# Folding the input-projection chunks that run beside the HGRN levels and the SSM pairs, with GpSimd's weight sums issued in quarters

## What was changed

Chunks 7 to 10 and 15 to 18 are folded too, so that all chunks from 4 to 25 are (22 of them). From chunk 7 on, each of POOL's four sums of a chunk is issued as four instructions of a quarter (128x256) with the semaphore on the last. `weight_sums(18)` stands ahead of the floor rows; 16 and 17 take the places between the pairs' rows that the loop already had for them.

```diff
-        FOLD = (4, 5, 6, 11, 12, 13, 14, 19, 20, 21, 22, 23, 24, 25)
+        FOLD = (4, 5, 6, 7, 8, 9, 10, 11, 12, 13, 14, 15, 16, 17, 18, 19, 20, 21, 22, 23, 24, 25)
+        PIECED = tuple(c for c in FOLD if c > 6)
...
-                V.tensor_tensor(s1, b12, b11, ALU.subtract).then_inc(s["fold_ready"], 1)
+                pieces = 4 if c in PIECED else 1
+
+                def minus(out_, in0, in1):
+                    m = 8 // pieces
+                    for q in range(pieces):
+                        at = slice(q * m, (q + 1) * m)
+                        last = V.tensor_tensor(out_[:, at, :], in0[:, at, :], in1[:, at, :], ALU.subtract)
+                    return last
+
+                minus(s1, b12, b11).then_inc(s["fold_ready"], 1)
                 pool.wait_ge(s["fold_ready"], 4 * n + 1)
-                V.tensor_tensor(s2, b22, s1, ALU.subtract).then_inc(s["fold_ready"], 1)
-                V.tensor_tensor(b12, b22, b12, ALU.subtract).then_inc(s["fold_ready"], 1)
+                minus(s2, b22, s1).then_inc(s["fold_ready"], 1)
+                minus(b12, b22, b12).then_inc(s["fold_ready"], 1)
...
-                V.tensor_tensor(s4, b21, s2, ALU.subtract).then_inc(s["fold_ready"], 1)
+                minus(s4, b21, s2).then_inc(s["fold_ready"], 1)
...
+            weight_sums(18)
             pool.wait_ge(s["e_ready"], SSH // 2)
             spread_rows(floor_rows, SSH + MLH, MLH).then_inc(s["floor_rows_in"], 16)
             for c in FOLD:
-                if 17 < c < 25:
+                if 18 < c < 25:
                     weight_sums(c)
```

## The program it belongs to

```python
u = rmsnorm(h, norm_mix_w)
proj = (u @ w_in)                      # 2048 x 6680: THE STAGE THAT IS CHANGED
hq, hf, hi, hg, mq, mk, mv, mo, mi, mf, sz, sxbc, sdt = split_last(proj, IN_SPLITS)
y_a = hgrn2_mixer(hq, hf, hi, hg, ...)         # 4 heads, "levels" and "heads" in the kernel
y_b = mlstm_mixer(mq, mk, mv, mo, mi, mf, ...) # 4 heads, "gate" in the kernel
y_c = mamba2_mixer(sz, sxbc, sdt, ...)         # 16 heads, "SSM pairs" in the kernel
h = h + concat(y_a, y_b, y_c) @ w_out
h = h + hierarchical_moe(rmsnorm(h, norm_ffn_w), ...)   # 32 experts, top-2
return rmsnorm(h, final_norm_w)[:, 16:]
```

## Baseline

| | us |
|---|---|
| median of 3 runs | 1470.86 |
| the profiled execution | 1470.89 |
| its span in the trace | 1469.1 |
| levels, tiles 14 to 21 | 122.3 to 198.7 |
| heads and norms, tiles 22 to 29 | 198.7 to 264.0 |
| SSM pairs, tiles 30 to 37 | 264.0 to 332.0 |
| gates, tiles 38 to 51 | 332 to 440 |
| output projection | 440 to 553 |
| experts | 553 to the end |

### One profiled run, no edit

The page is one execution under the profiler, slowest core; times in us unless marked ns, Lnnn a source line. Parts: engine busy times, 40 slices in busy tenths (PEclk is TensorE's granted clock), DMA queues, the critical chain, the costliest instruction groups (busy, mean ns, idle before and its releaser), DMA issues.

```text
span 1469.1 us, 20643 instructions
## 1 busy us (share of the span) xinstructions
PE 1271.8 (87%) x8706; PEld 761.1 (52%) x8706; DVE 542.7 (37%) x1211; ACT 217.2 (15%) x372; POOL 225.6 (15%) x163
## 2 busy tenths in 40 slices
PE   9999999999999999877886887687768877888897
PEld 7898899879999994322322232222223222323243
DVE  3554567434643215632322232223222322232235
ACT  3212414112150013000000000000000000001003
POOL 3180055016555721000000000000000000000000
PEclk9999999999999999988988888889988897886899
DMA  8653254445338769999999999999999999999998
GB/s 240 215 172 102 94 144 128 145 138 164 124 116 320 292 223 390 433 430 435 430 429 433 434 431 429 434 433 432 429 434 433 432 429 434 433 430 429 431 432 341
DMA packets 107191, 487.60 MB, mean 332 GB/s; under 512 B 20044, under 2 KB 92008, under 8 KB 92808
## 3 DMA queue, kind: packets, MB, share of 16 engines
q1 hardware_dynamic: 104608, 481.01, 81.1%
q0 software_dynamic: 1392, 5.47, 1.1%
q10 hardware_dynamic: 1130, 0.24, 0.1%
HBM read 482.36 MB, written 4.61 MB: 331 GB/s over the span
## 4 chain that ended last, share of the span: by engine, by line
PE 53%; DMA 45%; DVE 1%; POOL 1%; issue 0%; ACT 0%; SPq 0%; DVEq 0%; POOLq 0%
DMA big<-in_moe_w_dram 43%; PE bank L1777 22%; PE bank L2226 7%; PE bank L2141 5%; PE bank L2259 3%; PE bank L2272 3%; PE bank L1890 2%; PE bank L2195 2%; PE bank L2239 2%; PE bank L1927 1%; PE bank L1903 1%; DMA big<-in_w_in_dram 1%; PE bank L1969 1%; DMA big<-in_x_dram 1%; DVE big L1259 0%; PE bank L2202 0%
## 5 line engine op out<-in xcount | busy, mean ns | idle before, releaser
L2226 PE MATMUL bank<-big 128*32 128x512 f32 x2016 | 292.5, 734 | 177.8 <-DMA big<-in_moe_w_dram 176.6
L1777 PE MATMUL bank<-big 128*128 128x128 f32 (+4 forms) x2336 | 359.9, 315 | 1.1 <-DVE colc L1193 0.5
L1777 PEld LDWEIGHTS bank<-big 128*128 128x128 f32 x2336 | 323.0, 191 | 29.3 <-issue 1.4
L2226 PEld LDWEIGHTS bank<-big 128*32 128x32 f32 x2016 | 72.0, 131 | 394.6 <-DMA big<-in_moe_w_dram 205.3
L1609 DVE COPY big<-bank 128x512 f32<-128x512 f32 x32 | 22.1, 691 | 495.5 <-PE bank L2226 494.8
L1622 DVE TENSOR_TENSOR big<-big,bank 128x512 f32<-128x512 f32 x240 | 146.1, 679 | 12.4 <-PE bank L2272 12.4
L2259 PE MATMUL bank<-big 128*32 128x512 f32 x992 | 129.3, 668 | 0.3 <-DVE big L1614 0.3
L2272 PE MATMUL bank<-big 32*128 32x512 f32 x480 | 127.2, 633 | 0.7 <-ACT big L1041 0.7
L734 POOL COPY big<-big 32x512 f32<-32x512 f32 x4 | 2.4, 602 | 764.5 <-ACT big L1074 764.4
L2259 PEld LDWEIGHTS bank<-big 128*32 128x32 f32 x992 | 31.9, 120 | 92.3 <-issue 91.8
L2272 PEld LDWEIGHTS bank<-big 32*128 32x128 f32 x480 | 46.8, 183 | 61.8 <-DVE big L1622 41.3
(11 more groups left out here) (357 smaller groups left out, 1055.4 us busy)
## 6 DMA issues: line engine op xcount, KB each, us to landing
big<-in_moe_w_dram SPq DMA_DIRECT2D x89, 4096.0 KB, 32.7
big<-in_w_in_dram SPq DMA_DIRECT2D x25, 2048.0 KB, 8.3
big<-in_moe_w_dram SPq DMA_DIRECT2D x11, 2048.0 KB, 12.7
big<-in_w_out_dram SPq DMA_DIRECT2D x7, 2048.0 KB, 8.3
big<-in_moe_w_dram SPq DMA_DIRECT2D x6, 1024.0 KB, 7.7
h_rows<-big SPq DMA_DIRECT2D x1, 2176.0 KB, 14.1
big<-gate_rows POOLq DMA_DIRECT2D x8, 272.0 KB, 4.6
big<-h_rows SPq DMA_DIRECT2D x1, 2176.0 KB, 13.1
```

Of the source, the lines that this page charges most:

```text
L1777: last = V.matmul(outs, a, b, start=start and j == 0, stop=stop and j == n - 1)
L2226: last = V.matmul(pb[2 + r][CAP * g:CAP * (g + 1), :], xsT[:, k % 4, k // 4, :], wk, start=j == 0, stop=j == 3)
```

## Measured

The edit hardly moved the run time (+0.38%).

The kernel after takes 1476.37 us (median of 6 runs, 1474.67 to 1479.41) where the kernel before takes 1470.94 (6 runs, 1470.45 to 1471.94) on the same chip: a ratio of 1.0038, 95% interval 1.0026 to 1.005. It is slower by 5.4 us; 7.2 were forecast. The profiled execution took 1474.97 us, with a span of 1473.1. Lines of the kernel after are 11 higher.

What follows compares the result with a forecast made beforehand. PE was taken as the bound beside the levels and the SSM pairs, DMA in the experts. Levels +9.7, SSM -2.0, heads and gates -0.5 make +7.2 on 1470.89 us: forecast 1478.1, range 1463 to 1485.

Steps and rivals of the forecast that it cites:

- The bound: Levels and SSM pairs: PE is the bound, so PE time saved counts in full; the experts are bound by DMA.
- the fold's gain: PE's tiles: folding saves 6.5 us in tiles 14 to 21 and 7.1 us in tiles 30 to 37.
- the clean part: Tile 21's adds come early; the experts only shift by what the projection gains or loses; no size given.
- One DVE instruction per POOL instruction: DVE beside POOL's quarters: each held operation waits one POOL instruction, 1.16 us for 128x544, 0.88 for width 271.
- rival (a): DVE slips between quarters without being held (128x544 under about 0.8 us): not slower, 1463.9 us; chance 0.22.
- Levels, +9.7: Tiles 14 to 21: fold saves 6.5, PE's waits for DVE's adds cost 13.2 (even tiles) and 3.0 (odd).
- SSM, -2.0: Tiles 30 to 37 beside the SSM pairs: fold saves 7.1 us, waits behind held DVE operations cost 5.1.
- the three waits (0.8, 2.3, 2.0): SSM stretch: PE waits 0.8 us at pair 1, 2.3 at tile 32's block 1, 2.0 at tile 36's; together 5.1.
- Heads and gates, -0.5: Heads: the 1.19 us wait for the convolutions goes (-1.2), chunk 14's b12 comes about 0.7 late.
- The late b12 of chunk 14: Heads: b12 comes after 12 quarters, 8.5 us plus some 2 of contention, due at 10.3; about 0.7 late.
- The sum, +7.2: Whole kernel: levels 9.7, SSM -2.0, heads and gates -0.5 on 1470.89 us, so 1478.1; chance 0.60.
- Rival (b): The adds hide altogether and PE gains all of the fold: -14.8 us, 1456.1; chance 0.05.

Runs made afterwards that it cites:

- e9: e4 with POOL's sums from chunk 7 on in 2 instructions (halves) in place of quarters; 1467.4 us, ratio 0.998 to the kernel before.
- e4: The kernel after with DVE's adds moved to the head of the levels' loop, ahead of level_diff and level_scale; 1458.41 us, ratio 0.9915 to the kernel before.
- e5: The kernel after with every POOL sum whole (one instruction of 128x1024), folds and order as changed; 1504.4 us, ratio 1.0228 to the kernel before.
- e11: e4 with each POOL sum as one whole instruction of 128x1024; 1489.9 us, ratio 1.0133 to the kernel before.
- e10: e4 with each POOL sum as 8 instructions of 128x128; 1481.2 us, ratio 1.0075 to the kernel before.

## Afterwards

### Why the prediction was right, and where it was off

**The bound, the fold's gain and the clean part.** Right. A folded chunk with its two pairs takes 15.52 us (289.76 to 305.28; the rows gave 13.27 + 2 x 1.07 = 15.4), where two plain tiles with theirs take 17.2; tile 21 waits for nothing, and the experts only shift.

**One DVE instruction per POOL instruction.** Right for 128x544, 1.16 apart, and for the convolution's three of 128x271 (2.68 us, 0.89 each, for the 0.88 worked out). It is this that rival (a), 0.8 us or less, needed to be otherwise. The Trainium skill, "SBUF — State Buffer", section "Who interferes with whom", has the lock held for the whole instruction; the rows agree for quarters (1.24 us) as for whole sums (2.88).

**Levels, +9.7; measured +11.0.** The mechanism is as named, tile by tile: 3.17, 2.75, 2.69 and 2.77 in the even tiles (3.3 forecast), 0.88, 0.75 and 0.89 in the odd (1.0). The list shows 13.9, but a listed wait is counted from the modelled end of the block before: at tile 14 block 0 starts at 122.63 and block 1 at 127.91, 5.28 later, where 1.88 are due, so that the wait costs 3.40 for a listed 3.17, and at tile 15 (137.06, 140.06) 1.12 for 0.88. With 0.24 more for each of seven the waits cost 15.6, and the term said 16.2. To that come 1.7 of the clock dip at 173, for which the sum had no term, and 0.4 because the stretch starts later (122.71 against 122.32 in the chains). That is not of the change: at 79.8 us, ahead of the first quarter, PE waits 0.71 us for a whole sum of chunk 4, and in the kernel before 0.29. Together 9.7 - 0.6 + 1.7 + 0.4 = 11.2.

**SSM, -2.0; measured -5.7.** This is the term that was mis-sized. The waits were put at 5.1 us, from 0.78 us for a held operation in the mean over the widths 272, 144 and 16, six 4.7. Six took 3.17 and 3.66, 0.5 to 0.6 each, for a free 0.22 to 0.29, and none of the three waits (0.8, 2.3, 2.0) came; PE waits there for POOL alone, 0.45 once. The fold's gain is near the forecast: from the end of the first pair on, the stretch is 6.5 us shorter (7.1 forecast), and ahead of it 0.8 longer, most of that the wait for POOL. At halves (e9) the same six take longer:

```profile
298.16 4.66 DVE L1353 SCALAR_TENSOR_TENSOR big<-big,colc 128x272 f32<-128x272 f32 x6
...
308.23 6.42 DVE L1342 TENSOR_SCALAR big<-big,colc 128x272 f32<-128x272 f32 x6
```

So they are held, but with quarters not each for one instruction of POOL, since six of those take 6 x 0.70 = 4.2 at least. Narrow windows of the kernel after show which pass free:

```profile
292.09 0.48 DVE L1353 SCALAR_TENSOR_TENSOR big<-big,colc 128x272 f32<-128x272 f32 x1
292.50 0.35 DVE L1353 SCALAR_TENSOR_TENSOR big<-big,colc 128x144 f32<-128x144 f32 x1
292.78 0.69 DVE L1353 SCALAR_TENSOR_TENSOR big<-big,colc 16x16 f32<-16x16 f32 x1
...
295.51 0.34 DVE L1342 TENSOR_SCALAR big<-big,colc 128x272 f32<-128x272 f32 x1
...
292.10 1.35 POOL L671 TENSOR_TENSOR big<-big 128x256 f32<-128x256 f32 x1
295.52 1.00 POOL L671 TENSOR_TENSOR big<-big 128x256 f32<-128x256 f32 x1
```

The six are 272, 144 and 16 wide and then the same again. Behind the third, the held one of 16x16, the next passes free in each such run of the trace (the decays' fourth, 0.34 us; of the scores the fourth and the fifth, 0.48 and 0.35), and POOL's quarter there takes 1.00 or 1.35 in place of 0.72. So DVE does get a second turn behind a 16x16 operation. The prediction said that it did not, against rival (a), but the row it read that from the earlier trace rows lies beside the last of POOL's four sums, with no instruction of POOL behind it, and so could not show it. Why it happens here and not among the 128x544 stays open.

**Heads and gates, -0.5; measured -1.4 and +0.4.** The wait of 1.19 for the convolutions went, as said. The late b12 of chunk 14, which I charged with 0.7, did not come: the heads have no wait for POOL at all. Of the four waits for POOL (1.6 us) two, 0.71 and 0.22, lie ahead of the first quarter, one of 0.45 at chunk 15 and one of 0.19 at chunk 25, which with what a listed wait leaves out (0.24, above) is the gates' +0.4.

**The sum, +7.2; measured +5.4 by the medians, +4.1 by the profiled executions.** The mechanism of the levels is as forecast, but that the total came so near is partly luck: an SSM term 3.7 us too high stands against levels 1.3 too low, and the measured times hold dips of the clock (1.7 us in the profiled execution) for which the sum had no term.

**Rival (b)** had the right size, 1456, under a condition that the change doesn't meet. e4 meets it, at 1458.4.

### What to carry to other kernels

Where DVE's work and POOL's contend for SBUF, look at what stands ahead of the waited-for operation in DVE's list, and put the short operation that the bound engine waits for ahead of those that can be held; here one moved line was worth 18 us. Cut POOL's long instructions into pieces so short that a hold costs DVE little and no shorter, since each piece has its own fixed cost: with the adds first, 1, 2, 4 and 8 pieces gave 1489.9, 1467.4, 1458.4 and 1481.2 us. And count a wait of PE of some 3 us as more than its length, since the clock may fall behind it.

### What the hardware showed unexpectedly

- Behind waits of 2.7 us and more the granted clock fell in some cases (0.70 and 0.54 in the 4.6 us behind one of 2.69), and not behind others of about that length in the same execution (2.75, 2.77 and even 3.17). In e5 and e11 all twelve waits of 3.25 to 5.04 us were followed by slow blocks. Each such case cost 1.4 to 3.0 us over three blocks. The waits of 0.9 us were followed by none, nor were those of 1.65 to 2.34 in e9 and e11. What decides between the cases wasn't tested.
- The price of an instruction of POOL with two SBUF inputs: 0.44 us for 128x128, 0.70 for 128x256, 2.32 for 128x1024. The first two give a fixed part of 0.18 us (an estimate: 2 x 0.44 - 0.70), so that cutting a sum into 8 in place of 4 adds 0.7 us to it.
- A held 128x544 of DVE took 0.97 us beside eighths, 1.24 beside quarters, 1.79 beside halves and 2.88 beside whole sums. From DVE's timelines of e10 and of e9:

```profile
143.35 0.97 DVE L1301 TENSOR_TENSOR big<-big 128x544 f32<-128x544 f32 x1
```

```profile
145.99 1.79 DVE L1301 TENSOR_TENSOR big<-big 128x544 f32<-128x544 f32 x1
```

- Where one of six operations is 16x16, DVE got a second and even a third turn behind it while POOL's quarter stood (above); operations of 128x544 went one for one.
